# Routing, dot products and sums of one expert block spread differently over the mixers of another token set

**Trace summary.** How to read it: one execution, slowest core, us unless ns; L and a number is a source line. 1 busy time by engine, 2 the same in 40 slices (tenths; PEclk the granted TensorE clock), 3 DMA queues, 4 the chain that set the end, 5 groups by cost and what they waited for, 6 DMA issues and landing times.

```text
span 6428.7 us, 56156 instructions
## 1 busy us (share of the span) xinstructions
PE 4543.8 (71%) x18943; PEld 2913.9 (45%) x18943; DVE 4299.2 (67%) x8613; ACT 1383.8 (22%) x2712; POOL 3177.5 (49%) x2860
## 2 busy tenths in 40 slices
PE   5888997888676739082668789978877594553628
PEld 3664964446453324030247659545655442221203
DVE  3235767766697696887433367678778868779772
ACT  4315321421101112020144253114200021111101
POOL 0010034426477777777720100344465776777775
PEclk8998998999888869596879899989988897776859
DMA  4463045539799999999963510554597999999998
GB/s 159 144 224 114 1 157 200 207 119 380 269 366 379 354 375 380 384 393 376 410 236 105 210 69 1 196 195 159 232 355 297 364 390 325 362 374 407 374 403 326
DMA packets 559866, 1731.01 MB, mean 269 GB/s; under 512 B 49114, under 2 KB 61552, under 8 KB 559400
## 3 DMA queue, kind: packets, MB, share of 16 engines
q0 software_dynamic: 368640, 1342.34, 54.7%
q1 hardware_dynamic: 190942, 385.09, 16.6%
HBM read 1713.52 MB, written 16.35 MB: 269 GB/s over the span
## 4 chain that ended last, share of the span: by engine, by line
PE 43%; POOL 17%; DVE 16%; DMA 11%; issue 8%; ACT 4%; SPq 0%; DVEq 0%; ACTq 0%; POOLq 0%
PE ps L1348 17%; POOL arena L2526 7%; PE ps L908 6%; POOL states L2526 4%; POOL slab L2526 3%; DVE arena L1985 3%; DMA arena<-in_peer_v,peer_idxs 3%; PE ps L883 3%; DMA arena<-in_peer_u,peer_idxs 2%; DMA states<-in_peer_v,peer_idxs 2%; PE ps L1050 2%; PE ps L1062 2%; DVE states L1985 2%; POOL hT L2526 2%; PE ps L1267 1%
## 5 line engine op out<-in xcount | busy, mean ns | idle before, releaser
L2526 POOL DMA_INDIRECT arena<-in_peer_u,peer_idxs x604 | 729.7, 1208 | 528.2 <-DVE arena L1985 251.6
L1985 DVE CUSTOM_DVE_ANT_0 arena<-arena 128x1024 f32<-128x1024 f32 x604 | 736.7, 1228 | 129.1 <-DMA arena<-in_peer_u,peer_idxs 125.3
L2526 POOL DMA_INDIRECT arena<-in_peer_v,peer_idxs x522 | 557.5, 1068 | 229.7 <-issue 126.0
L1348 PE MATMUL ps<-states,arena 128*128 128x512 f32 x1008 | 462.4, 607 | 217.7 <-ACT arena L1715 206.3
L908 PE MATMUL ps<-hT,slab 128*128 128x512 f32 (+1 forms) x2048 | 589.5, 450 | 21.9 <-DVE arena L2273 14.5
L1348 PE MATMUL ps<-arena 128*128 128x512 f32 x1176 | 522.8, 594 | 11.2 <-DMA arena<-in_peer_v,peer_idxs 7.6
L2526 POOL DMA_INDIRECT states<-in_peer_v,peer_idxs x390 | 428.6, 1099 | 205.3 <-issue 81.8
L1715 ACT ACTIVATE arena<-consts,arena 128x128 f32<-128x128 f32 x768 | 302.4, 401 | 979.5 <-PE ps L1348 976.1
L2526 POOL DMA_INDIRECT states<-in_peer_u,peer_idxs x316 | 388.9, 1231 | 230.4 <-PE ps L1304 106.5
L1348 PE MATMUL ps<-slab,arena 128*128 128x512 f32 x552 | 246.2, 602 | 358.6 <-ACT arena L1715 357.1
L1267 PE MATMUL ps<-hT,slab 128*128 128x256 f32 (+1 forms) x2304 | 471.7, 360 | 22.2 <-DMA slab<-in_w_in 19.9
(11 more groups left out here) (312 smaller groups left out, 9070.9 us busy)
## 6 DMA issues: line engine op xcount, KB each, us to landing
slab<-in_w_in SPq DMA_DIRECT2D x88, 2048.0 KB, 9.3
slab<-in_ada_w SPq DMA_DIRECT2D x23, 2048.0 KB, 8.0
arena<-in_w_branch SPq DMA_DIRECT2D x36, 1024.0 KB, 18.3
slab<-in_w_out SPq DMA_DIRECT2D x12, 2048.0 KB, 16.4
slab<-in_peer_wq SPq DMA_DIRECT2D x12, 2048.0 KB, 17.3
arena<-mod_scratch SPq DMA_DIRECT2D x30, 512.0 KB, 12.8
arena<-in_peer_u,peer_idxs POOLq DMA_INDIRECT x604, 6.4
arena<-in_peer_v,peer_idxs POOLq DMA_INDIRECT x522, 6.4
```

Of the source, the lines that this page charges most:

```text
L1348: last = mm(ps[4 + half][:, :], diag[i % DIAGS], row(e, 1, j)[:, 512 * half:512 * half + 512], start=(i == 0), stop=(j == PE_SLOTS[-1]))
L1985: v.tensor_tensor_reduce(out=row(e, 0, j), in0=row(e, 0, j), in1=h_block(e), scale=1.0, scalar=0.0, op0=ALU.mult, op1=ALU.add, accum_out=p ...
L2526: g_.indirect_dma_start(out=row(e, table, j), out_offset=None, in_=(u_rows, v_rows)[table], in_offset=bass.IndirectOffsetOnAxis(ap=PKU["id ...
```

**Starting point.**

- median of 3 runs: 6441.69 us (6418.29 to 6446.67)
- the profiled execution: 6431.2 us, span 6428.7 us
- TensorE matmul busy: 4543.8 us (71%)
- VectorE busy: 4299.2 us (67%)
- GpSimd busy: 3177.5 us (49%)
- DMA over the span: 269 GB/s
- chain that ended last, by engine: PE 43%, POOL 17%, DVE 16%, DMA 11%, issue 8%, ACT 4%

**Task.**

```python
# 128 context tokens, then 512 latent tokens, D_MODEL 1024, two layers, all float32
def _peer(h, wq, subkeys, u_tab, v_tab):          # 5 blocks of 128 tokens in all
    def block(xb):
        qry = (xb @ wq).reshape(PEER_BLOCK, R_HEADS, 2, HALF_KEY)
        s = jnp.einsum('prsk,snk->prsn', qry, subkeys)
        s1, i1 = lax.top_k(s[:, :, 0], PEER_TOPK)
        s2, i2 = lax.top_k(s[:, :, 1], PEER_TOPK)
        ...
        top_s, top_pos = lax.top_k(cand_s, PEER_TOPK)      # routing: 8 heads x 16 experts a token
        idx = jnp.take_along_axis(cand_i, top_pos, axis=-1)
        gate = jax.nn.softmax(top_s, axis=-1)
        u = jnp.take(u_tab, idx, axis=0)                   # 128 rows of 1024 a token
        act = jax.nn.gelu(jnp.einsum('prkd,pd->prk', u, xb))   # the dot products
        v = jnp.take(v_tab, idx, axis=0)
        return jnp.einsum('prk,prkd->pd', gate * act, v)   # the sums
    ...

def _token_mix(h, p, lb, rot, s0):
    proj = h @ p['w_in']
    ...  # three mixers, each over both directions: gated delta rule, retention, HGRN2
    proj_b = jnp.einsum('btnm,nmd->btnd', branches, p['w_branch'])
    mixed = jnp.sum(gates * proj_b, axis=2)                # the merge
    return mixed @ p['w_out'], (f_dn, f_rt, f_hg)

def _layer(x, cond, p, lb, rot, s0):
    ...
    mix, finals = _token_mix(h, p, lb, rot, s0)
    x = _layernorm(ALPHA * x + g1 * mix, ...)
    ffn = _peer(h, ...)
    x = _layernorm(ALPHA * x + g2 * ffn, ...)
```

**Change tried.** Two of block 0's eight heads are routed before the first instruction of dnp, then 7 steps stand with each of dnp's twelve chunks and 6 with each level of the dn turns until all 224 are done, in turn 2 at level 2. From there on one dot product follows each direction of each level, 8 in turn 2 and 12 in turn 3; GpSimd fetches their rows between its own dn turns, in a ring of four slots. The dot products in rto drop from 24 to 12, and the 40 in hgp stand in its first ten chunks. The GELU and the coefficients of block 0 move from behind hg's start and end to hgp. The sums in hgo rise from 14 to 18, those of a merge step drop from 4 to 3, and what is left goes to the residual (one per yield, 24 of them) and behind the first routing of block 1.

```diff
--- before.py
+++ after.py
@@ -816,10 +816,13 @@
             ring += [tile[:, at:at + D] for at in range(0, tile.shape[1], D)]
         assert len(ring) == len(gathered)
         ST0, ST1, ST2, MROW, U0, U1, U2, U3, XTRA, LOW = range(10)
-        RINGS = {("P", 0): [U3, XTRA, ST0, U0, U1], ("P", 1): [U3, XTRA, ST0, ST1, ST2, U2]}
+        RINGS = {("P", 0): [U3, XTRA, U0, U1, ST0], ("P", 1): [U3, XTRA, ST0, ST1, ST2, U2]}
         for table in (0, 1):
             RINGS["A", table] = [ST0, ST1, ST2, MROW, U3, XTRA, U2, LOW]
             RINGS["B", table] = list(range(len(ring)))
+        TURN_DOTS = (0, 0, 8, 12)
+        LEAD = (4, 5)
+        FIRST_DOTS = LEAD[0] + sum(TURN_DOTS)
         slot_of, held_before, times_in = {}, {}, {}
         in_slot, filled, turn_of = {}, [0] * len(ring), {}
         for e in range(NB):
@@ -829,7 +832,7 @@
                 for j in range(SLOTS):
                     k = turn_of.get(key, 0)
                     turn_of[key] = k + 1
-                    s = own[k % len(own)]
+                    s = own[k % 4 if (e, table) == (0, 0) and j < FIRST_DOTS else k % len(own)]
                     slot_of[e, table, j], held_before[e, table, j] = s, in_slot.get(s)
                     in_slot[s] = (e, table, j)
                     filled[s] += 1
@@ -852,9 +855,8 @@
                 return (e - 1) * len(PE_SLOTS) + PE_SLOTS.index(j) + 1
             return SLOTS + (e - 1) * len(DVE_SLOTS) + DVE_SLOTS.index(j) + 1
 
-        DOTS_AT = {"rtp": 44, "rt": 3, "rto": 24, "hgp": 4}
-        SUMS_AT = {"hgo": 14, "merge": 4}
-        LEAD = (4, 5)
+        DOTS_AT = {"rtp": 44, "rt": 3, "rto": 12, "hgp": 4}
+        SUMS_AT = {"hgo": 18, "merge": 3}
 
         def need_row(eng, l, e, table, j):
 
@@ -1607,6 +1609,9 @@
                         w(hgp.dve, ("xf", c))
                         hgp.act.mark(fn(HG["G"][:, c - H, 0:tn], HG["G"][:, c - H, 0:tn], ACT.Exp, scale=-1.0), ("ex", c))
 
+                if s == "S":
+                    gelu(0)
+
                 def copy_v(b):
                     if b < nb:
                         w(hgp.pe, ("v", b))
@@ -1621,8 +1626,6 @@
                     if c % 2 == 1:
                         copy_v(c // 2)
                 hgp.join(act)
-                if s == "S":
-                    gelu(0)
 
                 def hg_turn(n):
                     for d in DIRS:
@@ -2094,6 +2097,7 @@
                 else:
                     peq["P"].join(dve)
                 mods1.join(dve)
+                prompt(routes, 2 * ROUTE_STEPS)
 
 
                 dnp.dve.begin()
@@ -2126,7 +2130,7 @@
                         l2 = c - 4
                         w(dnp.act, ("rn", l2))
                         dnp.dve.mark(stt(QK[:, l2, 0:tn], DN["rn"][:, l2 % 2, 0:tn], QSCALE if l2 < H else 1.0, QK[:, l2, 0:tn], ALU.mult, ALU.mult), ("l2", l2))
-                    prompt(routes, 6)
+                    prompt(routes, 7)
                 w(dnp.act, "cum_copied")
                 n8 = 8 * nb
                 gc3 = dn_by_block("gc", s)
@@ -2190,7 +2194,10 @@
                                 dn.dve.mark(v.copy_predicated(U["X"], bc_mid(level_mask[:, lv, d, :], H), heads(B[1][:, :])), ("X", lv, d, n))
                             w(dn.pe, ("ZT", lv, d, n))
                             dn.dve.mark(v.copy_predicated(U["XT"], bc_mid(level_mask[:, lv, 1 - d, :], H), heads(B[2][:, :])), ("XT", lv, d, n))
-                            prompt(routes, 3)
+                            if n > 2 or n == 2 and lv > 2:
+                                prompt(dots0, 1)
+                            else:
+                                prompt(routes, 3)
                         if n == 0 and lv % 2 == 0 and lv // 2 - 1 < DN_ROWS[l, s]:
                             row_sum(l, FIRST_ROW[l, s] + lv // 2 - 1, ps[(3, 7, 3)[lv // 2 - 1]])
 
@@ -2211,7 +2218,7 @@
                     dn_tail(n)
                 dn.join(dve)
                 dno.dve.begin()
-                branch_norm(dno, 0, (routes, ROUTE_STEPS * R_HEADS))
+                branch_norm(dno, 0, ((), 0))
                 if s == "S":
                     gate_step(0, 0)
                 dno.join(dve)
@@ -2266,6 +2273,8 @@
                 hgp.dve.begin()
                 hgp.dve.mark(v.memset(OACC[:, 0:nb, :], 0.0), "ozero")
                 for c in range(12):
+                    if c == 10:
+                        prompt(dots0, SLOTS)
                     w(hgp.act, ("raw", c))
                     if c < H:
                         hgp.dve.mark(ts(HG["q"][:, c, 0:tn], HG["q"][:, c, 0:tn], QSCALE, None, ALU.mult), ("qs", c))
@@ -2285,7 +2294,8 @@
                             src, dst = src[:, ::-1], dst[:, ::-1]
                         hgp.dve.mark(v.tensor_tensor_scan(out=dst, data0=C["ones"], data1=src, initial=0.0, op0=ALU.mult, op1=ALU.add),
                                      ("lf", c) if b == nb - 1 else ("scan", c, b))
-                prompt(dots0, SLOTS)
+                if s == "S":
+                    coefs(0)
                 hgp.join(dve)
 
                 def hg_start(n):
@@ -2357,8 +2367,6 @@
                         hg_start(n + 1)
                     hg_tail(n)
                 hg.join(dve)
-                if s == "S":
-                    coefs(0)
                 hgo.dve.begin()
                 branch_norm(hgo, 2, (sums0, SUMS_AT["hgo"]))
                 hgo.join(dve)
@@ -2553,10 +2561,13 @@
                 dn.pool.begin()
                 for n in range(nb):
                     dn_turn(n)
+                    if s == "S" and TURN_DOTS[n]:
+                        if not TURN_DOTS[n - 1]:
+                            pool.wait_ge(routed, R_HEADS)
+                            fetch(u0, LEAD[0])
+                        fetch(u0, TURN_DOTS[n])
                 dn.join(pool)
-                if s == "S":
-                    pool.wait_ge(routed, R_HEADS)
-                    fetch(u0, LEAD[0] + DOTS_AT["rtp"])
+                fetch(u0, DOTS_AT["rtp"])
                 rtp.join(pool)
 
                 def rt_turn(n):
```

**Forecast.** Where the dot products act, it took fetched rows and TensorE's waits behind them to bound the kernel. Terms of 25 - 7 + 9 gave 27 us a layer, 54 us in both: 6390 us expected, between 6345 and 6428.

**After the run.** Run time went down by 1.0%.

The kernel takes 6374.32 us (median of 6 runs, 6353.28 to 6389.55), against 6440.52 us before (6 runs, 6418.29 to 6448.81): ratio 0.9898, 95% interval 0.9876 to 0.9919, so 1.0% faster, some 66 us. The profiled execution has a span of 6373.3 us, that of the kernel before 6428.7 us.

The account below looks back on a forecast made before the run.

Parts of the forecast that it names:

- 12 dot products fewer in that output stage: In rto, where TensorE idles 28.2 us for an eviction behind 24 dot products, 12 fewer give back about 22 us a layer.
- The HGRN2 projections (the stage behind that one) ending earlier: In hgp TensorE's own products set the length; ending the dot products before chunk 10 gives perhaps 3 us more.
- Two heads routed before the first convolution chunk: Before dnp's first chunk, the two heads routed early fall into VectorE's 27 idle us and cost nothing.
- 20 dot products in the delta-rule turns for routing steps: In the dn turns, 7 us lost: 5 us waiting for the first row after routing, 2 us for longer levels.
- The merge with 3 rows a step instead of 4: In group A's merge, DMA engines filled by rows and weights; a step falls from 7.8 to 6.3 us, 36 us gained.
- The 5.3 us that the prediction calls TensorE's step: In group A's merge, TensorE's step was said to take 5.3 us, against 7.8 us a step for the merge.
- What the moved sums cost: The 24 moved sums cost 8 us in hgo, 8 in the residual, some 11 behind block 1's routing; 9 us gain left.
- The strongest way to a slower time: Sums delay block 1's fetches, merge stays weight-bound, dn waits every level: some 20 us a layer lost beyond gain, near 6480.

**Why the prediction was right.**

The main cause of the gain is that 12 of 24 dot products a layer were taken out of a stage in which TensorE has to wait until VectorE has done all of them. In the retention mixer's output stage the eviction that TensorE awaits follows the dot products in VectorE's order; with 24 of them TensorE waited 28.2 us, with 12 it waits 4.9 us. With 24 put back in that stage, 12 fewer in the HGRN2 projections and all else left changed, the wait was 27.56 us again and the kernel took 6424.68 us, a ratio of 0.9974 to before instead of 0.9898. The smaller part is the thinner merge (the stage that sums up the three mixers, in 24 steps, with 3 of the expert sums dealt into each step instead of 4): dealing the sums thinly without any of the rest took 6402.49 us, a ratio of 0.9951 (0.9923 to 0.9979).

Term by term, per layer (first layer, second layer), as the stages' lengths show it; the early routing, the dot products among the delta-rule turns and the moved GELU were not tried alone:

- 12 dot products fewer in that output stage, forecast 22 us: measured 23.3 and 20.3 us. Right, and for the reason given: each was a wait for its row plus 1.22 us of arithmetic ahead of TensorE. The prediction's own numbers, 12 times 1.22 and 0.5, give 20.6.
- The HGRN2 projections (the stage behind that one) ending earlier, forecast 3 us, with TensorE's own products setting the length: 7.0 and 4.6 us. The forecast part is TensorE's wait at the stage's end, which went from 5.2 to 1.5 us in both layers. In the first layer TensorE also waited 3.8 us between its products for VectorE's evictions behind the dealt dot products, and 0.4 us after; the forecast had this at nothing. With 40 dot products TensorE's own products do set the length: in the first layer it is busy for 113.6 of 115.5 us, and with 28 dot products beside them the stage took 113.5 us.
- Two heads routed before the first convolution chunk, forecast free, in 27 idle us: nearly free (the stage is 1.8 and 0.5 us longer), though the picture was off. They couldn't use the first 17 idle us, since VectorE still waits for the end of the stage before; in the first layer they ran from 536.5 to 557.9 us and held the first chunk up, and the chunks behind caught up because VectorE had had 1.7 us to spare ahead of each (18.6 us ahead of eleven of them before, 4.9 after).
- 20 dot products in the delta-rule turns for routing steps, forecast a loss of 7 us: 4.6 and 5.4 us. The wait for the first row was 2.18 and 2.52 us, not 5: in the first layer the row came 4.7 us after its fetch began, against 7.7 us for block 1's first row in the kernel before, and VectorE did other work of the level meanwhile. The other 19 dot products found their rows landed, so the rest of the loss, 2.4 and 2.9 us, is longer levels (forecast 2).
- The merge with 3 rows a step instead of 4, forecast 36 us gained: 42.8 and 39.4 us, 6.0 us a step where 6.3 was taken. The 5.3 us that the prediction calls TensorE's step are only the first 16 of its 24 products, at a mean granted clock of 0.68; a whole step takes 5.2 us at 1.00, so the number came out near by luck. The reason given, full DMA engines, holds for the kernel before (0.99 busy at 383 GB/s) but isn't all: with half the bytes in each row, four rows a step, the merge fell only to 163.4 and 159.9 us. There GpSimd's issuing of fetches, 1.2 us each whether half a row or a whole one, and its own additions held most of the chain of waits. Fewer rows take from both; the merge with three rows still has the DMA engines full (1.01) and TensorE busy for 128.74 of 144 us, and in the first layer GpSimd's issues, additions and gaps hold 60% of its chain.
- What the moved sums cost, forecast 27 us (8 in the HGRN2 output stage, 8 in the residual, 11 behind block 1's routing): measured 9.0 and 5.6 us in the output stage, and 20.8 and 18.8 us from the merge's end to block 1's first dot product, 29.8 and 24.4 us in all. Of the second number the residual is 5.3 and 5.1 us, less than forecast, and the stretch behind block 1's routing 15.5 and 13.7 us, more: the 14 sums there wait 7.7 and 5.8 us for their own rows.

The sum was forecast at 27 us a layer and measured 37.1 and 34.4 us; the merge is the term that was taken too small by most, the HGRN2 projections next. The whole came to 66 us against 54. The strongest way to a slower time had three parts. Block 1's fetches were indeed held behind the moved sums: the first began 16.8 us after the routing instead of 2.2 in the first layer, part of the cost of about 20 us a layer. The other two, a merge still bound by its weights and waits for rows at every level of the delta-rule turns, did not come (only the first of 20 dot products there waited for its row), and the merge's gain was twice that cost.

How the two halves add: the kernel with the dot products moved and the sums left as before took 6388.58 us, a ratio of 0.9925 (0.9898 to 0.9952), that with the sums alone 0.9951. By the stages they gave 53.6 and 26.7 us, both together 71.5 us, so 9 us less than their sum. Only 1.5 of these 9 us lie in the stages that hold the sums; the rest lies in stages that the sums don't touch, so it is scatter between executions as far as the traces show. TensorE's mean granted clock over both its levels (1.2 and 2.4 GHz) was 0.89 of full speed in the merge before and 0.96 after. Its products held 3% of the chain of waits in the merge before, so the lower clock can have cost little there; what the higher one is worth in the merge after wasn't tried.

The Trainium skill bears on the merge: the section "Bandwidth" of its page "DMA: Bandwidth & Descriptors" gives 425 GB/s for one core streaming 16 MB from HBM; the merge before, at a mean of 383 GB/s with the DMA engines 0.99 busy, stands below that, and no run here streams alone. The Trainium skill says in the same page's section "SWDGE vs HWDGE vs iDMA" that GpSimd's cores compute the descriptors (the orders to the DMA engines) of DMAs issued there in software; the trace agrees that a fetch costs GpSimd time, 1.2 us on average in that merge whether the row is whole or half.

**What to carry to other kernels.**

Work that is dealt out between an engine's instructions cost its full time here where another engine waits for the instruction behind it, and little where the other engine has its own work: 12 dot products cost 22 us in one stage and 2 us in the next. So look for the idle time whose releaser stands behind dealt-out work, and move that work to the turns where the owner has slack, even if its inputs must be made ready earlier. Where fetched rows fill a stage, count both limits, bytes and issues, before judging how many rows a step can bear, and charge the moved ones at their new place: here that cost two thirds of what the merge gained (54 of 82 us over both layers).

**What the runs showed of the hardware that was not expected.**

In the first layer's merge an indirect fetch of 128 rows took GpSimd 1.20 us on average for 512 values a row and 1.19 to 1.26 us for 1024, so halving the bytes didn't shorten the issue. The issue isn't a fixed time either: the shortest took 0.93 us in every trace, and in the merge of the kernel after, where each brings 1024 values too, the mean was 1.35 and 1.42 us; what lengthens it was not tried. From issue to landing the medians fell from 8.6 and 8.7 us to 5.3 and 5.9 us in the same merge, with the DMA engines 0.82 instead of 0.99 busy.
